# Two layers of a gated mixer trunk: the low part of the modulated activations is subtracted on GpSimd, not on VectorE

**Trace summary.** The page is one execution under the profiler, slowest core; times in us unless marked ns, Lnnn a source line. Parts: engine busy times, 40 slices in busy tenths (PEclk is TensorE's granted clock), DMA queues, the critical chain, the costliest instruction groups (busy, mean ns, idle before and its releaser), DMA issues.

```text
span 1479.0 us, 17690 instructions
## 1 busy us (share of the span) xinstructions
PE 1361.0 (92%) x6916; PEld 1144.1 (77%) x6916; DVE 1011.1 (68%) x1275; ACT 662.7 (45%) x914; POOL 126.1 (9%) x238
## 2 busy tenths in 40 slices
PE   2799988999899888999989999989998998899996
PEld 2688867798699776888878888878877976688885
DVE  6677766697676657787567786569767656756546
ACT  0444433557534325444334444356673343444431
POOL 4000111000000101110010011010100000000000
PEclk9999998999899989999989999999998998999998
DMA  9487884676444434887737878456654533365751
GB/s 354 145 285 266 287 288 146 214 218 210 130 141 157 159 111 143 273 285 284 268 113 237 275 269 325 150 170 189 205 173 133 184 115 114 116 194 179 223 185 72
DMA packets 194083, 295.19 MB, mean 200 GB/s; under 512 B 14248, under 2 KB 158160, under 8 KB 194000
## 3 DMA queue, kind: packets, MB, share of 16 engines
q1 hardware_dynamic: 173488, 220.57, 45.3%
q0 software_dynamic: 20512, 73.48, 14.2%
HBM read 292.97 MB, written 1.05 MB: 199 GB/s over the span
## 4 chain that ended last, share of the span: by engine, by line
PE 79%; DVE 8%; ACT 4%; DMA 4%; issue 3%; SPq 0%; POOL 0%; ACTq 0%; DVEq 0%
PE pg L872 66%; DMA aw<-in_w_ada_dram 2%; PE pt L1191 1%; PE pt L1179 1%; PE pt L897 1%; ACT whi L499 1%; DVE acc L1463 1%; PE pt L1189 1%; PE pt L836 1%; DVE acc L1383 1%; DVE wlo L1432 1%; DMA pro<-in_w_ada_dram 1%; DVE x L1536 1%; DVE lnw L1534 1%; PE pt L845 1%
## 5 line engine op out<-in xcount | busy, mean ns | idle before, releaser
L1432 DVE TENSOR_TENSOR wlo<-wraw,whi 128x1024 fp32r<-128x1024 f32 (+1 forms) x408 | 486.2, 1202 | 359.4 <-ACT whi L499 358.7
L499 ACT ACTIVATE whi<-wraw 128x1024 fp32r<-128x1024 f32 (+1 forms) x408 | 422.9, 1040 | 512.0 <-PE pg L872 499.1
L872 PE MATMUL pg<-whi,hhi 128*128 128x512 f32 x1056 | 432.5, 410 | 12.0 <-DVE wlo L1432 9.5
L872 PE MATMUL pg<-wlo,hhi 128*128 128x512 f32 x1056 | 419.5, 397 | 0.0
L872 PE MATMUL pg<-whi,hlo 128*128 128x512 f32 x1056 | 419.3, 397 | 0.0
L872 PEld LDWEIGHTS pg<-whi,hhi 128*128 128x128 f32 x1056 | 204.3, 193 | 56.4 <-issue 12.0
L872 PEld LDWEIGHTS pg<-whi,hlo 128*128 128x128 f32 x1056 | 203.1, 192 | 44.4
L872 PEld LDWEIGHTS pg<-wlo,hhi 128*128 128x128 f32 x1056 | 203.9, 193 | 41.8 <-issue 1.9
L1463 DVE SCALAR_TENSOR_TENSOR acc<-aw,sc,acc 128x1024 f32<-128x1024 f32 x128 | 163.8, 1280 | 26.1 <-DMA aw<-in_w_ada_dram 22.8
L872 PE MATMUL pg<-whi,athi 128*128 128x512 f32 x352 | 140.2, 398 | 6.6 <-DVE wlo L1432 5.7
L385 POOL DMA_DIRECT2D aw<-in_w_ada_dram x128 | 68.1, 532 | 838.2 <-DVE acc L1463 830.4
(11 more groups left out here) (309 smaller groups left out, 1268.9 us busy)
## 6 DMA issues: line engine op xcount, KB each, us to landing
wraw<-in_ffn_w_up_dram SPq DMA_DIRECT2D x176, 512.0 KB, 4.8
aw<-in_w_ada_dram POOLq DMA_DIRECT2D x128, 512.0 KB, 5.6
wraw<-in_w_in_dram SPq DMA_DIRECT2D x104, 512.0 KB, 4.8
wraw<-in_ffn_w_down_dram SPq DMA_DIRECT2D x88, 512.0 KB, 4.4
pro<-in_w_ada_dram SPq DMA_DIRECT2D x8, 1024.0 KB, 14.1
wraw<-in_w_branch_dram SPq DMA_DIRECT2D x16, 512.0 KB, 4.4
wraw<-in_w_o_dram SPq DMA_DIRECT2D x16, 512.0 KB, 3.9
lnbc<-in_ln_g_dram POOLq DMA_DIRECT2D x6, 512.0 KB, 6.0
```

The lines of the kernel that those rows point to most:

```text
L499: act.activation(whi[:, n % 4, 0:size], wraw[:, q, o:o + size], ACT.Copy).then_inc(S["w_hi"], 1)
L872: ins = pe.matmul(out_ap, a[i], b[j], start=first and n == 0, stop=last and n == 2, skip_group_check=group)
L1432: dve.tensor_tensor(lo, a, whi[:, n % 4, 0:size].bitcast(F32), ALU.subtract).then_inc(S["w_lo"], 1)
```

**Timings so far.**

| what | value |
|---|---|
| median of 3 runs | 1476.68 us (1476.36 to 1477.59) |
| span of the profiled execution | 1479.0 us |
| TensorE matmul busy | 1361.0 us, 92% of the span |
| VectorE busy | 1011.1 us, 68% |
| ScalarE busy | 662.7 us, 45% |
| GpSimd busy | 126.1 us, 9% |
| mean granted TensorE clock | 0.964 of full speed |
| chain that ended last | TensorE 79%, VectorE 8%, ScalarE 4%, DMA 4%, issue 3% |

**Reference program.**

```python
def _modulate(x, m):
    return x * (1.0 + m[:, 1]) + m[:, 0]

for l in range(DEPTH):                       # DEPTH = 2
    mod = (silu(c) @ w_ada[l] + b_ada[l]).reshape(B, 3, 3, D_MODEL)[:, :, :, None, :]
    m = mod[:, 0]
    y = _swiglu(_modulate(x, m), ffn_w_up[l, 0], ffn_w_down[l, 0])
    x = _layer_norm(ALPHA * x + 0.5 * (1.0 + m[:, 2]) * y, ln_g[l, 0], ln_b[l, 0])
    m = mod[:, 1]
    y = _mixer(_modulate(x, m), w_in[l], ...)     # attention, stick-breaking, gated delta rule
    x = _layer_norm(ALPHA * x + (1.0 + m[:, 2]) * y, ln_g[l, 1], ln_b[l, 1])
    m = mod[:, 2]
    y = _swiglu(_modulate(x, m), ffn_w_up[l, 1], ffn_w_down[l, 1])
    x = _layer_norm(ALPHA * x + 0.5 * (1.0 + m[:, 2]) * y, ln_g[l, 2], ln_b[l, 2])
```

**Patch.** The subtraction that fills `hlo` leaves VectorE's `h_split` and becomes a GpSimd instruction with the same operands, the same two waits and the same semaphore. GpSimd runs the two of each joint behind `rstds` and ahead of `stage_loads`, whose first instruction is the clear of `acc`. At the start it runs them ahead of the first clear.

```diff
@@ gpsimd
+            def h_low(at, k, t):
+
+                pool.wait_ge(S["h_hi"], at("h_hi", NT * k + t + 1))
+                pool.wait_ge(S["h_hia"], at("h_hia", NT * k + t + 1))
+                pool.tensor_tensor(hlo[:, :, t * P:(t + 1) * P], lnw[:, t, :].rearrange("p (k s) -> p k s", k=KD),
+                                   hhi[:, :, t * P:(t + 1) * P].bitcast(F32), ALU.subtract).then_inc(S["h_lo"], 1)
...
             for g in range(2):
                 ada_load(g)
+            for t in range(NT):
+                h_low(counter(None), 0, t)
...
+                def h_lows(s):
+                    for t in range(NT):
+                        h_low(at, s, t)
...
                 stage_loads(0)
                 rstds(0)
+                h_lows(0)
                 stage_loads(1)
...
                 rstds(1)
+                h_lows(1)
                 stage_loads(2)
                 rstds(2)
+                if l < DEPTH - 1:
+                    h_lows(2)
...
@@ vector, h_split
                 dve.tensor_copy(hi[:, half:KD, :], src[:, half:KD, :]).then_inc(S["h_hi"], 1)
-                dve.wait_ge(S["h_hi"], at("h_hi", NT * k + t + 1))
-                dve.wait_ge(S["h_hia"], at("h_hia", NT * k + t + 1))
-                dve.tensor_tensor(hlo[:, :, t * P:(t + 1) * P], src, hi.bitcast(F32), ALU.subtract).then_inc(S["h_lo"], 1)
```

**Predicted.** TensorE was taken to bound the kernel; one split ahead of GpSimd at each joint and nothing gained at the start gave 1476.7 + 4.5, about 1481.2 us, range 1475.5 to 1487.5.

**Outcome.** The edit cost 0.96% of the run time.

The changed kernel is slower. Its median was 1489.56 us in four runs (1487.67 to 1495.25) beside 1477.13 us for the kernel before, also in four (1476.36 to 1478.91); the ratio is 1.0096, with a 95% interval of 1.0071 to 1.0122.

The account below looks back on a forecast made before the run.

Parts of the forecast that it names:

- freed VectorE time buys nothing at the joints: At the five joints, 1.23 us freed on VectorE for each of twelve subtractions was claimed to gain nothing, being off the path.
- The estimate of 1.8 to 2.7 us: One GpSimd subtraction, estimated from its clear's 0.9 us per 1024 elements, with two reads and a write.
- the cast would end early: At a joint, tile 0's cast, without GpSimd's clear beside it, should take 0.43 us instead of 1.60, ending near 254.6.
- one split would go first: At each joint one VectorE weight split precedes GpSimd's subtraction; `hlo` comes near 258.4, about 0.9 us late; called likeliest.
- both splits first: At each joint both VectorE weight splits precede GpSimd's subtraction: 2.1 us late, 10 us in all.
- The slack: At a joint, tile 0's subtraction on VectorE ends at 257.01, the transposes at 257.51: about half a microsecond to spare.
- five joints lose 4.5 us: Loss over the five joints with one split ahead of GpSimd, about 0.9 us late at each.
- The start: At the kernel's start two subtractions leave TensorE's path: up to 1.2 us back, or nothing if GpSimd blocks the first split.
- The case of 10 us: Both VectorE weight splits go ahead of GpSimd's subtraction at the joints, 2.1 us late, 10 us in all.
- The way to the other side: The engines do not collide and the start gains 1.2 us, so the kernel ends near 1475.5 us.

**Why the prediction was wrong in size, and right in direction and in the mechanism at tile 0.**

The forecast was about 1481.2 us, 4.5 us over the kernel before, with a range of 1475.5 to 1487.5. Measured were 1489.56 us against 1477.13 (1.0096 of the time before), and 1486.89 against 1476.41 in a larger second sample (1.0064, interval 1.0041 to 1.0087): a loss of about 9 to 14 us.

The main cause: GpSimd's subtraction and VectorE's two-input weight splits both read SBUF, and each waited until the other's whole instruction was done. At each of the five joints VectorE's first split comes first, and both engines run late from there, so that tile 1's low part is ready 10.1 us behind tile 0's cast and not 8.1. The five joints together became 8.8 us longer. With the three splits of each joint reading PSUM in place of the weight (so one SBUF input, and a low part that isn't the weight's) the subtractions fell from 3.26 and 3.44 us to 2.36 and 2.39 us, and the kernel took 1.0016 of the time before (0.9993 to 1.0039).

Point by point:

- That freed VectorE time buys nothing at the joints was right. With GpSimd's clear held back and the subtraction left on VectorE, tile 0's cast fell from 1.60 to 0.43 us and the kernel took 0.9992 of the time before (0.9966 to 1.0018).
- The estimate of 1.8 to 2.7 us for one subtraction on GpSimd came out: 2.35 us where nothing is in its way, against 1.23 us on VectorE, a ratio of 1.91. The Trainium skill ("GPSIMD Engine Reference", Elementwise — side-by-side cycle accounting) gives 4497 ns against 2293 ns for an addition of twice the length, a ratio of 1.96; the traces here are close to it.
- That the cast would end early and one split would go first was right. The other case, both splits first, did not occur: VectorE's second split waited, 3.37 us long.
- That tile 0's matmuls would then be about 0.9 us late came out (3.82 us behind the cast and not 3.02, so 0.80 us), but by luck in part, since two errors nearly cancelled. The low part was expected 4.25 us behind the start of the cast and came at 3.77. The slack was read as half a microsecond, from the end of the transposes' row at 257.51 us; but in the same trace the first matmul starts at 257.17, so VectorE's subtraction, done at 257.01, had less than 0.2 us.
- With the second input in PSUM neither engine waited (2.35 us for two splits, 2.36 us for the subtraction); with both inputs in SBUF both did. The Trainium skill ("SBUF — State Buffer", Who interferes with whom) states that a VectorE instruction with two SBUF inputs contends with a GpSimd instruction that reads SBUF; the traces agree.
- The step that failed is the sum "five joints lose 4.5 us". It priced tile 0 alone and took the joint to go on from there. Tile 0's part was about right: 0.80 us at each joint, 4.0 in all. But the shutting out works both ways. VectorE's pair of splits took 4.51 us and not 2.35, so tile 1's modulation and cast were done 6.6 us behind the start of tile 0's cast, where with the splits on PSUM they were done at 5.2 (255.52 less 250.28). By then a third weight split was also ready on VectorE, went first by 0.03 us, and GpSimd waited again: 3.44 us. In the two traces of the changed kernel TensorE waited 2.8 and 4.2 us longer, over five joints, for tile 1's low part. The rest, 2.0 and 0.5 us, lies within tile 0's matmuls. Together the matmuls of tile 1 came 1.75 us late in the mean, about twice the 0.9 us forecast.
- That step was tested by removing the collision at tile 0 alone (its two splits read PSUM, the third split reads SBUF): tile 1's subtraction then started at 5.7 to 5.8 us, ahead of the third split, and took 2.39 us at the first joint; the joints came to 42.2 us, against 41.97 before. The kernel took 1.0024 of the time before (0.9996 to 1.0052), an interval that still touches the changed kernel's, so here the trace decides.
- With only tile 1's subtraction on GpSimd the kernel took 0.9999 (0.9971 to 1.0027), and with only tile 0's 1.0018 (0.9994 to 1.0042). By these medians the loss of the whole is more than the two. The traces offer the reason: tile 1's low part is ready at 8.2 and 7.9 us in the halves, and at 10.1 in the whole.
- The start was forecast to give 0 to 1.2 us back. GpSimd went first there and VectorE's first split took 3.26 us; the first matmul came 0.64 us later, but tile 1's first no later (52.11 and 52.64 us in the two traces, against 52.62 before). "Nothing" was right.
- The case of 10 us, both splits ahead of GpSimd, is near the measured loss in number only; it is not what happened.
- The way to the other side, no collision and 1475.5 us, did not happen.

What stays open: how the 9.4 us divide between the tiles. With only tile 0's subtraction on GpSimd the one trace has joints 7.6 us longer without any wait for tile 1: tile 0's matmuls start 0.8 us late at each, and more of them ran at the lower clock level. The time, though, rose by 2.7 us only (-0.9 to 6.2). Outside the joints single executions differ by up to 15 us, so the sum of one trace is not a time. Open too is the larger loss of the four first runs, 12 to 14 us, of which the joints are 8.8. Between the third and the fourth joint a stretch was 3.3 us longer in both traces of the changed kernel (191.6 to 195.0 us), in the first of them with eleven matmuls more spaced as at the lower clock level; in the other kernels it took 191.6 to 193.4 us. No run here shows that the change does this.

**What to carry to other kernels.**

Before work is moved from VectorE to GpSimd, list the VectorE instructions with two SBUF inputs that become ready at the same moment, the freed one's successors above all. Here one such split of 1.22 us cost GpSimd's instruction 0.9 to 1.1 us, and the split behind it was itself held for 2.2 us. Follow the delay to the next use of both engines, since an engine that comes late once may lose the next race too. A GpSimd subtraction that was first in line cost nothing measurable here, though it takes nearly twice VectorE's time; work out the order of arrival at the joint, and not the engine's speed alone.

**What the runs showed of the hardware.**

- GpSimd and VectorE took turns instruction by instruction: with two VectorE splits back to back, GpSimd waited for the first (3.26 us instead of 2.35), and the second split waited for GpSimd (3.37 instead of 1.22). The waits are inside the durations of the rows, so a row that is longer than its like was the sign of a collision here.
- A two-input VectorE instruction with one input in PSUM ran beside GpSimd's subtraction with no loss (2.35 us for two, 2.36 us). A GpSimd clear, which only writes, did not lengthen a two-input split (1.19 us), but did lengthen a cast (1.60 us for 0.43).
- The spread of the kernel before over 31 executions was 1470.84 to 1487.45 us, wider than the effect; its first three runs had lain within 1.3 us.
